# Score products of a hybrid decoder step in three passes of rounded parts, with the low parts made on VectorE

**Profiler page.** How to read it: one execution, slowest core, us unless ns; L and a number is a source line. 1 busy time by engine, 2 the same in 40 slices (tenths; PEclk the granted TensorE clock), 3 DMA queues, 4 the chain that set the end, 5 groups by cost and what they waited for, 6 DMA issues and landing times. The chain is left out here.

```text
span 940.7 us, 18449 instructions
## 1 busy us (share of the span) xinstructions
PE 928.3 (99%) x6833; PEld 907.8 (96%) x6833; DVE 772.2 (82%) x1231; ACT 464.4 (49%) x684; POOL 106.7 (11%) x110
## 2 busy tenths in 40 slices
PE   8999999999999999999999999999999999999996
PEld 8999999999999999999999999999999999999995
DVE  6899985988698869876455569999888999889997
ACT  6654452445336324634833345456545555455664
POOL 3011330042006001500231000000000000000001
PEclk9999999999999999999999999999999999999998
DMA  6245216211620352042342222233222223232122
GB/s 219 68 150 198 69 57 224 90 45 56 246 90 23 134 191 90 23 150 87 117 140 68 89 73 84 90 108 106 102 90 91 90 68 113 90 116 109 46 91 100
DMA packets 22460, 98.56 MB, mean 105 GB/s; under 512 B 2929, under 2 KB 5122, under 8 KB 17909
## 3 DMA queue, kind: packets, MB, share of 16 engines
q1 hardware_dynamic: 19576, 77.13, 24.9%
q0 software_dynamic: 1984, 19.72, 5.7%
q10 hardware_dynamic: 832, 0.88, 0.3%
HBM read 85.28 MB, written 12.44 MB: 104 GB/s over the span
## 5 line engine op out<-in xcount | busy, mean ns | idle before, releaser
L1301 PE MATMUL ps<-h_hi,w_hi 128*128 128x288 f32 x896 | 193.7, 298 | 0.0
L1301 PE MATMUL ps<-h_lo,w_hi 128*128 128x288 f32 x896 | 191.7, 295 | 0.0
L1301 PE MATMUL ps<-h_hi,w_lo 128*128 128x288 f32 x896 | 191.4, 295 | 0.0
L793 ACT ACTIVATE w_hi<-raw 128x1024 fp32r<-128x1024 f32 x76 | 80.4, 1058 | 177.4 <-PE ps L1301 174.2
L1301 PEld LDWEIGHTS ps<-h_hi,w_hi 128*128 128x128 f32 x896 | 143.5, 189 | 1.3 <-issue 0.6
L1301 PEld LDWEIGHTS ps<-h_hi,w_lo 128*128 128x128 f32 x896 | 144.3, 189 | 0.0
L1301 PEld LDWEIGHTS ps<-h_lo,w_hi 128*128 128x128 f32 x896 | 144.2, 188 | 0.0
L1692 DVE TENSOR_TENSOR w_lo<-raw,w_hi 128x1024 fp32r<-128x1024 f32 x76 | 94.2, 1240 | 48.9 <-ACT w_hi L793 48.8
L1917 DVE SCALAR_TENSOR_TENSOR conv<-a_p,vec,conv x120 | 97.6, 813 | 0.2
L1569 PE MATMUL ps<-cols_b,late 128*128 128x288 f32 x432 | 62.8, 295 | 0.1
L1569 PE MATMUL ps<-cols_a,main 128*128 128x288 f32 x432 | 62.9, 295 | 0.0
(11 more groups left out here) (362 smaller groups left out, 1857.3 us busy)
## 6 DMA issues: line engine op xcount, KB each, us to landing
raw<-w_head_in SPq DMA_DIRECT2D x40, 512.0 KB, 3.5
raw<-w_fp_in SPq DMA_DIRECT2D x18, 1024.0 KB, 4.9
cs<-st_c_in POOLq DMA_DIRECT2D x4, 2048.0 KB, 9.6
c_s_out<-cs POOLq DMA_DIRECT2D x4, 2048.0 KB, 7.7
raw<-w_fo_in SPq DMA_DIRECT2D x8, 1024.0 KB, 4.9
x<-xT_in SPq DMA_DIRECT2D x16, 288.0 KB, 4.1
raw<-w_cgcv_in SPq DMA_DIRECT2D x8, 512.0 KB, 3.6
raw<-w_ga_in SPq DMA_DIRECT2D x8, 512.0 KB, 3.5
```

The source lines that it names most:

```text
L793: act.activation(w_hi[:, s, :], raw[:, s, :], ACT.Copy).then_inc(hi_ready, 1)
L1301: last = pe.matmul(ps[:, 2 * s + b, 0:HALF], wt[:, w, k * P:k * P + P], src[:, k, b * HALF:b * HALF + HALF], start=(k == 0 and wt is w_hi ...
```

**Old kernel.**

| what | before |
|---|---|
| median time, 3 runs | 941.68 us (941.08 to 942.81) |
| the profiled execution's own time | 942.27 us |
| its span | 940.7 us |
| TensorE busy | 928.3 us (99%) |
| VectorE busy | 772.2 us (82%) |
| ScalarE busy | 464.4 us (49%) |
| GpSimd busy | 106.7 us (11%) |
| mean granted TensorE clock | 0.996 |

**Computes.**

```python
s = jnp.einsum('bhjd,bhsd->bhjs', qc, kc) * w_intra
num = (jnp.einsum('bhjs,bhsd->bhjd', s, vc)
       + w_inter[..., None] * jnp.einsum('bhvk,bhjk->bhjv', C, qc))
nq = jnp.sum(s, axis=-1) + w_inter * jnp.einsum('bhk,bhjk->bhj', n, qc)
...
C_new = decay[..., None, None] * C + jnp.einsum('bhs,bhsv,bhsk->bhvk', w_s, vc, kc)
```

**Change tried.** The score products take three passes of rounded parts instead of plain float32 products. ScalarE rounds q and k to high parts, VectorE subtracts them in place for the low parts. Since that overwrites k, the keys are turned before unit 5, ahead of it, and the values after the scores, where both stood together; each group of turned rows fills a bank with two tiles. The samples' q is kept in a copy. The weights' low part of unit 7 goes behind the score blocks on VectorE, and one convolution tap moves from place 4 to place 6 of the list. The core of the diff:

```diff
-S_USE, T_USE, I_USE, K_USE, PV_USE, CP_USE, CS_USE, N_USE, HT_USE = 0, 5, 10, 11, 13, 18, 20, 28, 29
-USES = 32
-READER = ["dve"] * 5 + ["act"] * (5 + 1 + 2 + 5 + 2) + ["dve"] * (8 + 1 + 3)
+TK_USE, S_USE, TV_USE, I_USE, K_USE, PV_USE, CP_USE, CS_USE, N_USE, HT_USE = 0, 3, 8, 11, 12, 14, 19, 21, 29, 30
+USES = 33
+READER = ["act"] * 3 + ["dve"] * 5 + ["act"] * (3 + 1 + 2 + 5 + 2) + ["dve"] * (8 + 1 + 3)
...
-DVE_HEAD_STEPS = 89
-CONV_TAPS = (4, 5, 5, 5, 4, 4, 2, 2, 0, 0)
+DVE_HEAD_STEPS = 90
+CONV_TAPS = (4, 5, 5, 5, 3, 4, 3, 2, 0, 0)
...
+        qk_lo = nc.alloc_sbuf_tensor_at("qk_lo", [P, 2, 2, T], F32R, offset=head_base)
+        cp = sb("cp", [2, VE])
+        q_hi = nc.alloc_sbuf_tensor_at("q_hi", [P, 2, T], F32R, offset=(place[0] - 4 * (2 * T - NB * VE)) // 32 * 32)
...
+        def k_hi(k):
+            return kvn_lo[:, 0:NB, HD + k * P:HD + k * P + P]
+
+        def k_hi_samples():
+            return kvn_lo[:, NB, HD:HD + 2 * P].rearrange("p (k t) -> p k t", k=2)[:, :, 0:TS]
+
+        def of_prompt(t):
+            return t[:, 0:TP].rearrange("p (s t) -> p s t", s=NB)
...
+                act.wait_ge(dve_read, h * DVE_USES + START)
+                act.wait_ge(cp_free, h + START)
+                for k in range(2):
+                    act.wait_ge(slot_read[k], h * (PER_HEAD // 2) + (C_B + 1))
+                    act.activation(q_hi[:, k, :], qkv[:, 0, k, :], ACT.Copy).then_inc(qk_hi_ready, 1)
                 hi_of(2)
...
-                for j in range(4, 6):
-                    hi_of(j)
-                    evac_bias(h, j, halves(qkv[:, 2, :, :], j - 4))
+                for k in range(2):
+                    act.wait_ge(slot_read[k], h * (PER_HEAD // 2) + (C_B + 2))
+                    act.activation(k_hi(k), of_prompt(qkv[:, 1, k, :]), ACT.Copy).then_inc(qk_hi_ready, 1)
+                act.activation(k_hi_samples(), qkv[:, 1, :, TP:T], ACT.Copy).then_inc(qk_hi_ready, 1)
+
+                def turned_rows(first_use, g, c):
+
+                    use(first_use + g)
+                    if g < NB // 2:
+                        act.activation(kvn[:, 2 * g:2 * g + 2, c:c + HD],
+                                       bank(first_use + g)[:, 0:2 * HD].rearrange("p (s c) -> p s c", s=2), ACT.Copy)\
+                            .then_inc(act_read, 1)
+                    else:
+                        act.activation(kvn[0:TS, NB, c:c + HD], bank(first_use + g)[0:TS, 0:HD], ACT.Copy)\
+                            .then_inc(act_read, 1)
+
+                hi_of(4)
+                evac_bias(h, 4, halves(qkv[:, 2, :, :], 0))
+                for g in range(3):
+                    turned_rows(TK_USE, g, 0)
+                hi_of(5)
+                evac_bias(h, 5, halves(qkv[:, 2, :, :], 1))
...
-                for i in range(5):
-                    use(T_USE + i)
-                    n = P if i < NB else TS
-                    act.activation(kvn[0:n, i, 0:2 * HD], bank(T_USE + i)[0:n, :], ACT.Copy).then_inc(act_read, 1)
+                for g in range(3):
+                    turned_rows(TV_USE, g, HD)
...
+                def turn_rows(first_use, of):
+
+                    for g in range(3):
+                        use(first_use + g)
+                        for t in range(2 * g, min(2 * g + 2, NB + 1)):
+                            n = P if t < NB else TS
+                            for c in range(2):
+                                o = t % 2 * HD + c * P
+                                last = pe.transpose(bank(first_use + g)[0:n, o:o + P],
+                                                    qkv[:, of, c, t * P:t * P + n], ident[:, :])
+                        last.then_inc(attn_ready, 1)
+
+                for j in range(1, 5):
                     head_unit(j)
-
                 for s in range(2):
                     pe.wait_ge(slot_read[s], h * (PER_HEAD // 2) + (C_B + 2))
+                turn_rows(TK_USE, 1)
+                head_unit(5)
+
+                pe.wait_ge(qk_lo_ready, h * 5 + 5)
                 for s in range(5):
                     use(S_USE + s)
                     t0, n, rows_ = (s * P, TP - s * P, P) if s < NB else (TP, TS, TS)
                     for k in range(2):
-                        last = pe.matmul(bank(S_USE + s)[0:rows_, 0:n], qkv[:, 1, k, t0:t0 + rows_],
-                                         qkv[:, 0, k, t0:t0 + n], start=(k == 0), stop=(k == 1))
+                        of_hi = kvn_lo[:, s, HD + k * P:HD + k * P + rows_]
+                        of_lo = qk_lo[:, 1, k, t0:t0 + rows_]
+                        for keys, queries in ((of_hi, q_hi), (of_hi, qk_lo[:, 0]), (of_lo, q_hi)):
+                            last = pe.matmul(bank(S_USE + s)[0:rows_, 0:n], keys, queries[:, k, t0:t0 + n],
+                                             start=(k == 0 and keys is of_hi and queries is q_hi),
+                                             stop=(k == 1 and keys is of_lo))
                     last.then_inc(attn_ready, 1)
 
                 for s in range(2):
                     pe.wait_ge(slot_read[s], h * (PER_HEAD // 2) + (C_B + 3))
-                for s in range(5):
-                    use(T_USE + s)
-                    n = P if s < NB else TS
-                    for c in range(4):
-                        last = pe.transpose(bank(T_USE + s)[0:n, c * P:c * P + P],
-                                            qkv[:, 1 + c // 2, c % 2, s * P:s * P + n], ident[:, :])
-                    last.then_inc(attn_ready, 1)
+                turn_rows(TV_USE, 2)
...
-                    last = pe.matmul(bank(I_USE)[0:TS, HD:HD + SB], qkv[:, 0, k, TP:T],
+                    last = pe.matmul(bank(I_USE)[0:TS, HD:HD + SB], q_samples[:, k, :],
...
-                    steps.on(dve.tensor_copy(alone(0, k), qkv[:, 0, k, TP:T].rearrange("p (b j) -> p b j", b=SB)))
+                steps.on(dve.tensor_copy(q_samples[:, :, :], qkv[:, 0, :, TP:T]))
                 steps.settle()
+                dve.wait_ge(qk_hi_ready, h * 5 + 2)
                 for k in range(2):
-                    dve.tensor_tensor(alone(1, k), qkv[:, 0, k, TP:T].rearrange("p (b j) -> p b j", b=SB),
-                                      alone(0, k).bitcast(F32), ALU.subtract).then_inc(qm_ready, 1)
-                lo_of(4)
-                split_lo(h * PER_HEAD + (U_B + 7), 1)
+                    dve.tensor_tensor(qk_lo[:, 0, k, :], qkv[:, 0, k, :], q_hi[:, k, :].bitcast(F32), ALU.subtract)\
+                        .then_inc(qk_lo_ready, 1)
+                for k in range(2):
+                    steps.on(dve.tensor_copy(alone(0, k), by_sample(q_hi[:, k, TP:T].bitcast(F32))))
+                dve.wait_ge(qk_lo_ready, h * 5 + 2)
+                for k in range(2):
+                    dve.tensor_copy(alone(1, k), by_sample(qk_lo[:, 0, k, TP:T].bitcast(F32))).then_inc(qm_ready, 1)
+                split_lo(h * PER_HEAD + (U_B + 6), 0)
+                use(TK_USE + 2)
+                dve.wait_ge(qk_hi_ready, h * 5 + 5)
+                for k in range(2):
+                    dve.tensor_tensor(of_prompt(qk_lo[:, 1, k, :]), of_prompt(qkv[:, 1, k, :]), k_hi(k).bitcast(F32),
+                                      ALU.subtract).then_inc(qk_lo_ready, 1)
+                dve.tensor_tensor(qk_lo[:, 1, :, TP:T], qkv[:, 1, :, TP:T], k_hi_samples().bitcast(F32), ALU.subtract)\
+                    .then_inc(qk_lo_ready, 1)
+                taps(4)
                 for s in range(5):
                     use(S_USE + s)
                     dve.wait_ge(w_ready, h * 11 + (4, 7, 9, 10, 11)[s])
                     parts, o, n = (P, W_OFF[s], TP - s * P) if s < NB else (TS, W_OFF[s], TS)
                     dve.tensor_tensor(wts[0:parts, o:o + n], bank(S_USE + s)[0:parts, 0:n], wts[0:parts, o:o + n],
                                       ALU.mult).then_inc(dve_read, 1)
+                split_lo(h * PER_HEAD + (U_B + 7), 1)
                 taps(5)
```

More of the change, by code:

```diff
@@ L309, in build @@
         wvs = nc.alloc_sbuf_tensor_at("wvs", [P, SB, HD], F32R, offset=head_base + 4 * 2 * T)
+        qk_lo = nc.alloc_sbuf_tensor_at("qk_lo", [P, 2, 2, T], F32R, offset=head_base)
         kvn_base = place[0]
         kvn = sb("kvn", [5, 2 * HD + 2])
+        cp = sb("cp", [2, VE])
+        q_hi = nc.alloc_sbuf_tensor_at("q_hi", [P, 2, T], F32R, offset=(place[0] - 4 * (2 * T - NB * VE)) // 32 * 32)
+        assert NB * VE < 2 * T <= (NB + 2) * VE
         num = sb("num", [5, VE])
@@ L318, in build @@
         cs = sb("cs", [SB, 2, HD])
-        cp = sb("cp", [2, VE])
         cs_lo_base = place[0]
@@ L335, in build @@
         inter_lo = sb("inter_lo", HD)
+        q_samples = sb("q_samples", [2, TS])
         assert place[0] <= x_base + 4 * KT * T
@@ L566, in build @@
         spread_done = sem("rstd_spread_done")
+        qk_hi_ready = sem("qk_hi_ready")
+        qk_lo_ready = sem("qk_lo_ready")
         y_ready = sem("y_ready")
@@ L955, in _ @@
                 act.activation(w2_hi[:, :], wts[:, 0:W_OFF[NB]], ACT.Copy).then_inc(pvhi_ready, 1)
```

(28 more changed lines are left out.)

**Outcome.** Change in run time: +0.28%.

The changed kernel takes 944.07 us (median of 18 runs, 942.90 to 945.74) against 941.50 us before (18 runs). The ratio is 1.0028, 95% interval 1.0021 to 1.0034: 2.6 us slower.

What follows compares the result with a forecast made beforehand. The prediction took TensorE to bound the kernel, busy for 99% of the span. A gain of 0.3 to 1 us per head made 1 to 4 us over four heads, less some waiting about 1.5: 940.2 us, range 937.0 to 944.0.

Steps and rivals of the forecast that it cites:

- its own gain: TensorE, per head: 4.8 us of float32 products give way to 4.5 us of rounded ones; 1 us gained if narrow blocks go faster.
- the five terms of that sum: Scores on TensorE: 6 products each for blocks of 512, 384, 256, 128 and 64 columns, together put at 4.5 us.
- The two groups of transposes: Key and value transposes on TensorE: they only move, so no gain or cost was claimed for them.
- The step that failed: Behind the scores: split done at 209.4, used at 210.73; 1.3 us of slack takes up a 1.2 us delay, barely.
- The way to the slower side that was named: Delayed taps behind the scores push the samples' split 1 us past its use in every head: about 944 us.
- The narrow products that stood beside it: Scores on TensorE: narrow rounded products might run no faster than float32 ones, also ending at about 944 us.
- the least likely case: Whole kernel: slower by over 0.2%, chance 0.27, against 0.40 for faster by over 0.2% and 0.33 for within 0.2%.

**Why the prediction was wrong.**

The main cause of the measured outcome: TensorE gained 0.8 us per head and lost 1.6 us in waits, because the convolution taps behind the scores collide with GpSimd, and the change had taken away the slack that used to hide this. The taps run on VectorE ahead of its split of the samples' keys and values into high and low parts; GpSimd makes the low parts of the old states in the same stretch. TensorE waited 0.9 us for GpSimd in unit 6, the projection unit behind the scores, and 0.7 us for the split behind that unit. With those four taps moved to the head's end and all else as changed, the kernel took 937.89 us against 940.93 before; as changed it took 944.07 against 941.50. With GpSimd's rows cut to 32 of 512 columns it took 938.25 against 940.93.

The two waits are not two separate prices. VectorE works without a pause from the last score block to the end of the split, so TensorE's waiting in unit 6 does not move the split: it is done 17.1 us after the first score product, and TensorE starts on it at 17.4 us, where it starts at 15.85 us when nothing holds it up. That alone is 1.5 us. By these rows, curing the wait for GpSimd alone would gain nothing, as the wait for the split would be longer by as much; no run tried that.

Point by point:

- That TensorE bounds the heads, and that its own gain would be 0.3 to 1 us per head with the low part of k hidden ahead of the scores, held. The scores fell from 4.79 to 4.10 us, where 4.5 had been reckoned (the five terms of that sum, 1.4, 1.1, 0.7, 0.7 and 0.7, make 4.6): the 64-column blocks start 0.06 us apart and not 0.11, while 128-column ones do take 0.11. The two groups of transposes, counted as equal, came out 0.2 us shorter. The low part of k was done 1.9 us before it was wanted (1 us forecast).
- The step that failed is the sentence that 1.3 us of slack between the split and its use takes up a delay of 1.2 us. Both were measured against a use that stood still. The split did come later, by 0.8 us after the first score product (17.1 us, 16.4 before), less than forecast. But the shorter scores, and the key transposes moved ahead of unit 5 (the projection unit in front of the scores), brought TensorE to its use sooner: 15.85 us after the first score product when nothing holds it up, 17.69 before. Slack of 1.3, less 1.85, less 0.8: the split is 1.3 us late. A quicker bounding engine had moved the deadline of everything beside it.
- The second miss is a wait the prediction had no term for, the one for GpSimd. Before, GpSimd was three old states ahead and idle for 2.3 us before the fourth. After, TensorE starts unit 6 sooner (5.2 us after the first score product, 7.1 before) and the weights' low part and the taps slow GpSimd's rows, so its eight rows run without a pause, 12.34 us, 1.54 each, against TensorE's steps of 1.27 us.
- The way to the slower side that was named, the delayed taps pushing the split 1 us past its use for about 944 us, comes near to what was measured, but partly by luck: the delay of 0.8 us would have stayed within the slack, and the use that came 1.85 us sooner was in no term. The narrow products that stood beside it were no cost. It was held for the least likely case.

Two runs show that it takes both parts. The weights' low part of unit 7, a subtraction on VectorE, moved behind the scores in the kernel before cost nothing that the runs resolve (941.40 us against 940.93, ratio 1.0003, interval 0.9994 to 1.0012): the split came 1.0 us later, within slack. The changed kernel with that low part put back ahead of the score blocks took 941.14 us against 940.93: the shorter scores without the move are worth little either, as a later read of the first score block (0.25 us per head) and GpSimd's rows beside the taps (0.35 us in unit 6) use most of the gain up. Together they cost 2.6 us. Which of the two, shorter scores or moved transposes, takes more of the slack follows from the rows only (0.7 and about 1.2 us); a kernel with one of them alone was not tried.

The collision itself is plain in the rows. A tap is a 512-column and a 64-column row; they take 0.74 and 0.28 us when GpSimd is quiet and 1.8 and 1.3 us when it runs, the short one as long as one of GpSimd's own rows, whose shortest in this head is 1.27 us. In 2.94 us VectorE gets one tap done and GpSimd two rows, in turns. The Trainium skill, SBUF — State Buffer, section "Who interferes with whom", calls the port pair that VectorE and GpSimd share an exclusive lock, and says that a VectorE instruction with two SBUF inputs contends with a GpSimd instruction that reads SBUF. The trace agrees: 0.28 us becomes 1.3 us, a whole row of GpSimd, and not a share of it, and GpSimd's row at 201.03 us, issued while a 512-column row runs, takes 1.74 us.

**What to carry to other kernels.**

When the bounding engine gets quicker in one stage, or work is moved out of the stage, take the same time off the slack of every transfer and every side engine's result that it uses later in that stage, before adding work beside it. Where two late results are waited for one behind the other, the later one sets the price, and their waits are not to be added as if each could be cured alone. Work of VectorE that reads two operands from SBUF is best put where GpSimd is quiet: here moving four taps took the changed kernel from 2.6 us slower than before to 3.0 us faster. A move that costs nothing by itself can cost as soon as a second change has used up the slack, so the pair has to be reckoned together.

**What the runs showed of the hardware that was not expected.**

- Rounded products are not slow when narrow: with a 128x128 stationary tile, 128 columns start 0.11 us apart and 256 columns 0.12 us, and with a 128x64 tile 64 columns 0.06 us.
- A collision reaches single-operand rows too: the cast and the scaling of 64x256 elements in the split take 0.28 and 0.34 us when GpSimd is quiet, and 1.30 and 1.37 us beside it.
- At a granted clock of 1.00, the higher level (2.4 GHz), the first five projection units of the first head took 6.24 us each in the changed kernel's profile and 6.40 us in the one before, with the same instructions; units 1 to 4 of the later heads took 6.40 us in both. That is 0.8 us of a profiled span. It does not come with the change: the kernel before with the weights' low part moved shows the 6.24 us too, and the changed kernel with that low part put back shows 6.40. No run here shows what sets it.
